# Expert weights of a mixture-of-experts block read as whole rows, with the pair loop unrolled

## The diff under test

Named by the new code's lines, all in `experts`:

- **Loads.** The ring has 8 slots of 12 KB per partition (96 KB in all, as before). A load of w1 or w3 is now 128 whole rows of 2816 columns, so a piece of contiguous memory is 11264 bytes. w2 comes in six loads of 3 x 128 rows and two of 2 x 128, with pieces of 4096 bytes as before. An expert takes 24 loads (8 x w1 and w3 in turn, then 8 x w2); before, a pair took 36. The order of the bytes changes: all of w1 and w3 of an expert, then all of its w2. The `w_out` halves cover three slots, so five expert loads start before the `w_out` product and three after it.
- **PE.** `up(e)` goes over the 8 row blocks outside and the 6 column blocks inside, with the sums of all six column blocks held in banks 0 to 5. The number and the shapes of these matmuls stay. The 22 transposes of an expert come together, in three groups (`TG`), and then all of `down`. The gather of the next pair stands between the transposes and `down` of the odd expert, the gate and slot matmuls at the same place of the even expert. The scatter of a pair goes two matmuls at a time between row blocks 2 to 5 of the next pair's first `up`, over two banks instead of three.
- **DVE and ACT.** DVE takes `down`'s sum out of PSUM and multiplies it by `g2` on the way (L1634; before, ACT copied). It adds each scattered piece directly to `h1` (L1609), so the accumulators, their clearing and the pass L1617, L1618 are gone. `hid` and `sg` lie in the mixer's old buffers.
- **`g2` and `final_g`** are broadcast during the top-k search, with POOL making the source tile (L1359), PE the matmuls (L1398) and ACT the copies (L1517).
- **The end.** ACT loads the square root's table ahead (L1542), squares and roots go by block of 128 tokens, DVE scales each block into `h2`, and four DMAs of 512 KB write the output.
- **Loops.** The 8 pairs are written out on every engine instead of looped.

```diff
-        SLOTS, OUTW = 6, 2
-        FCH = 6
-        STEPS = 2 * FCH
-        LOADS = 3 * STEPS
-        ring = m.sb("expert_ring", [P, SLOTS, KD * 512])
...
-        HB, TB, YB, MB = (0, 1), 2, (3, 4), (5, 6, 7)
+        TB, YB, SB = (6, 0, 1), 7, (6, 7)
+        GB_, RB = (2, 3), 4
...
+        W2 = [(0, 3), (3, 3), (6, 3), (9, 3), (12, 3), (15, 3), (18, 2), (20, 2)]
+        TG = [(0, 8), (8, 8), (16, 6)]
+        LOADS = 2 * KD + len(W2)
+        assert LOADS % SLOTS == 0
...
+            e, i = n // LOADS, n % LOADS
+            if i in (2 * KD - 2, 2 * KD - 1):
+                return sem("up_mm"), FB * (e + 1)
+            return slot_free, FREES * e + (i if i < 2 * KD else i - 2) + 1
...
-            with sp.Fori(0, NE // 2) as it:
-                for n, (kind, s_) in enumerate(loads):
-                    e, j = s_ // FCH, s_ % FCH
-                    w = width(j)
-                    sp.wait_ge(slot_free, it * LOADS + n + 1)
-                    if kind == "w2":
-                        src = t["exp_w2"][0, bass.ds(it * 2 + e, 1), j * 512:j * 512 + w, :].rearrange("a (f p) n -> p (a f) n", p=P)
-                        dst = slot(n)[:, 0:(w // P) * D].rearrange("p (f n) -> p f n", n=D)
-                    else:
-                        src = t["exp_" + kind][0, bass.ds(it * 2 + e, 1), :, j * 512:j * 512 + w].rearrange("a (k p) n -> p (a k) n", p=P)
-                        dst = slot(n)[:, 0:KD * w].rearrange("p (k n) -> p k n", k=KD)
-                    sp.dma_start(dst, src).then_inc(ring_in[(n + OUTW) % SLOTS], 16)
-            sp.wait_ge(sem("out_ok"), NL)
-            sp.dma_start(out[0].rearrange("(t p) d -> p t d", p=P), h1[:]).then_inc(out_s, 16)
-            sp.wait_ge(out_s, 16)
+
+            def load(n):
+                e, i = n // LOADS, n % LOADS
+                if i < 2 * KD:
+                    src = t["exp_w1" if i % 2 == 0 else "exp_w3"][0, e, (i // 2) * P:(i // 2 + 1) * P, :]
+                    dst = slot(n)[:, 0:DE]
+                else:
+                    f0, nf = W2[i - 2 * KD]
+                    src = t["exp_w2"][0, e, f0 * P:(f0 + nf) * P, :].rearrange("(f p) n -> p f n", p=P)
+                    dst = slot(n)[:, 0:nf * D].rearrange("p (f n) -> p f n", n=D)
+                sp.dma_start(dst, src).then_inc(ring_in[n % SLOTS], 16)
+
+            for n in range(OUTS, SLOTS):
+                load(n)
+            sp.wait_ge(sem("mix_mm"), 2 * NL)
+            for n in range(OUTS):
+                load(n)
+            for n in range(SLOTS, NE * LOADS):
+                sp.wait_ge(*freed(n - SLOTS))
+                load(n)
...
+                if e % 2 == 0:
+                    choose(e // 2)
+                elif e < NE - 1:
+                    gather(e // 2 + 1)
+                pe.wait_ge(sem("ys_ok"), 2 * e)
+                for g, (f0, nf) in enumerate(TG):
...
+            gather(0)
+            for e in range(NE):
+                up(e)
+                down(e)
+            for i in range(8):
+                scatter(NP - 1, i)
...
                                  posc[:, tt, :].unsqueeze(2).to_broadcast([P, NE, CAP]), ALU.is_equal).then_inc(sem("sel_ok"), 1)
-            for hf in range(2):
-                last = vv.memset(yacc[hf][:], 0.0)
-            link(last)
...
             v.wait_ge(sem("bcast_ok"), 5)
+
+            def add_out(q, i):
+                y = h1[:, i // 2, (i % 2) * 512:(i % 2) * 512 + 512]
+                v.wait_ge(sem("scatter_mm"), 8 * q + i + 1)
+                vv.tensor_tensor(y, y, ps[:, SB[i % 2], :], ALU.add).then_inc(sem("acc_ok"), 1)
...
+
             for tt in range(NL):
-                for hf in range(2):
-                    c = slice(hf * 512, hf * 512 + 512)
-                    link(vv.tensor_tensor(yacc[hf][:, tt, :], yacc[hf][:, tt, :], bc[:, 0, c], ALU.mult))
-                    last = vv.tensor_tensor(h1[:, tt, c], h1[:, tt, c], yacc[hf][:, tt, :], ALU.add)
-                last.then_inc(sem("final_h"), 1)
```

More of the change, by code:

```diff
@@ new lines, in _ @@
+            for n in range(OUTS, SLOTS):
[6 more added lines that the diff above has]
+                load(n)
+            for tt in range(NL):
+                sp.wait_ge(sem("out_ok"), tt + 1)
+                sp.dma_start(out[0, tt * P:(tt + 1) * P, :], h2[:, tt, :]).then_inc(out_s, 16)
+            sp.wait_ge(out_s, 16 * NL)
@@ L1368, in _ @@
             last.then_inc(sem("affT_mm"), 1)
+            for i in range(2):
+                pe.wait_ge(sem("brs_ok"), 4 + i)
+                for j in range(8):
+                    last = pe.matmul(ps[:, 4 + 2 * i + j // 4, (j % 4) * P:(j % 4 + 1) * P], brs[:, j, :], keep["brow"][:, :], start=True, stop=True)
+                last.then_inc(sem("bcast_mm"), 1)
             pe.wait_ge(sem("pos_ok"), 1)
@@ L1517, in _ @@
-            a.wait_ge(sem("final_h"), NL)
-            for tt in range(NL):
-                if tt:
-                    a.wait_ge(sem("square"), NL + tt)
-                a.activation(h2[:, 0, :], h1[:, tt, :], ACT.Square, accum_out=small[:, 5, tt:tt + 1]).then_inc(sem("square"), 1)
-            a.wait_ge(sem("square"), 2 * NL)
-            a.activation(small[:, 6, :], small[:, 5, :], ACT.Sqrt, scale=1.0 / D, bias=keep["eps"][:, 0:1]).then_inc(sem("root"), 1)
+            for i in range(2):
+                a.wait_ge(sem("bcast_mm"), 4 + i)
+                a.copy(bc[:, i, :].rearrange("p (b n) -> p b n", b=2), ps[:, 4 + 2 * i:6 + 2 * i, :]).then_inc(sem("bcast_ok"), 1)
```

323 lines of the change are left out of this document (162 added, 161 removed).

## What the kernel has to compute

```python
aff = jax.nn.softmax((h @ router_w).astype(F32), axis=-1)
gate, idx = lax.top_k(jnp.swapaxes(aff, 1, 2), cap)          # cap = 64 tokens per expert
xs = jax.vmap(lambda hb, ib: hb[ib])(h, idx)
hid = jax.nn.silu(jnp.einsum('becd,edf->becf', xs, w1)) * jnp.einsum('becd,edf->becf', xs, w3)
ys = jnp.einsum('becf,efd->becd', hid, w2) * gate[..., None].astype(h.dtype)
# ys is added back to the rows idx of a zero array; then h = h + g2 * that, and rmsnorm(h, final_g)
```

## Baseline

| | |
|---|---|
| median of 3 runs | 3069.97 us |
| the profiled execution's span | 3070.6 us |
| PE busy, share of the span | 2441.6 us, 80% |
| DVE, ACT, POOL busy | 691.2, 448.5, 279.8 us |
| bytes moved by DMA | 609.69 MB |
| expert loads | 240 of 2048 KB and 48 of 1024 KB |
| chain of waits that ended last: PE, DMA | 26%, 20% of the span |

### Profiler output for the unedited kernel

The page is one execution under the profiler, slowest core; times in us unless marked ns, Lnnn a source line. Parts: engine busy times, 40 slices in busy tenths (PEclk is TensorE's granted clock), DMA queues, the critical chain, the costliest instruction groups (busy, mean ns, idle before and its releaser), DMA issues.

```text
span 3070.6 us, 41742 instructions
## 1 busy us (share of the span) xinstructions
PE 2441.6 (80%) x16757; PEld 1374.6 (45%) x16757; DVE 691.2 (23%) x1246; ACT 448.5 (15%) x964; POOL 279.8 (9%) x472
## 2 busy tenths in 40 slices
PE   7999996638868778687848787978888787888874
PEld 7555663427648467385432232323223232322322
DVE  0110225545273262542240010101001010100103
ACT  1110002122133131221010010100001010100101
POOL 0000001026115042070000000000000000000000
PEclk9998896858759578587859898999999899999987
DMA  5112110000000000000518999999999999999993
GB/s 215 72 58 110 68 65 1 1 11 3 2 1 3 1 1 3 0 3 1 193 55 325 392 374 392 388 391 391 389 392 390 391 387 391 392 388 392 387 393 133
DMA packets 274124, 609.69 MB, mean 199 GB/s; under 512 B 7414, under 2 KB 41396, under 8 KB 274004
## 3 DMA queue, kind: packets, MB, share of 16 engines
q1 hardware_dynamic: 273140, 604.69, 52.8%
q0 software_dynamic: 864, 3.15, 0.3%
HBM read 605.72 MB, written 2.10 MB: 198 GB/s over the span
## 4 chain that ended last, share of the span: by engine, by line
PE 26%; DMA 20%; DVE 2%; ACT 1%; issue 1%; SPq 1%; ACTq 0%; DVEq 0%; POOL 0%; POOLq 0%
DMA expert_ring<-in_exp_w_dram 20%; PE moe_psum L1405 14%; PE moe_psum L1429 5%; PE moe_psum L1386 2%; PE moe_psum L1351 2%; PE moe_psum L1447 2%; SPq L1320 1%; ACT hidden_T L1501 1%; PE moe_psum L1363 0%; PE moe_psum L1417 0%; PE moe_psum L1343 0%; PE moe_psum L1392 0%; PE moe_psum L1390 0%; PE moe_psum L1453 0%; PE moe_psum L1357 0%
## 5 line engine op out<-in xcount | busy, mean ns | idle before, releaser
L1405 PE MATMUL moe_psum<-expert_ring,tokens_of_pair 128*64 128x512 f32 (+1 forms) x3072 | 676.6, 597 | 161.1 <-DMA expert_ring<-in_exp_w_dram 161.1
L1405 PEld LDWEIGHTS moe_psum<-expert_ring,tokens_of_pair 128*64 128x64 f32 x3072 | 240.6, 146 | 598.9 <-issue 450.1
L1429 PE MATMUL moe_psum<-expert_ring,hidden_T 128*64 128x512 f32 x1408 | 335.2, 617 | 64.5 <-ACT hidden_T L1501 45.5
L1603 DVE TENSOR_TENSOR hidden<-silu_out,moe_psum 64x512 f32<-64x512 f32 x96 | 62.0, 645 | 1148.0 <-ACT silu_out L1493 1148.0
L1493 ACT ACTIVATE silu_out<-moe_psum 64x512 f32<-64x512 f32 x96 | 53.2, 555 | 1129.7 <-PE moe_psum L1405 1129.7
L1429 PEld LDWEIGHTS moe_psum<-expert_ring,hidden_T 128*64 128x64 f32 x1408 | 100.7, 140 | 227.5 <-issue 171.8
L305 PE MATMUL front_psum<-xn_latent,w_ring 128*128 128x512 f32 (+1 forms) x384 | 180.9, 630 | 0.0
L267 PEld LDWEIGHTS front_psum<-silu_c,w_ring 128*128 128x128 f32 x768 | 132.6, 274 | 7.8 <-issue 7.6
L267 PE MATMUL front_psum<-silu_c,w_ring 128*128 128x2 f32 x768 | 131.8, 309 | 4.8 <-DMA w_ring<-in_mod_w_dram 4.8
L854 POOL TENSOR_TENSOR merge_a<-gram,merge_masks 64x256 f32<-64x256 f32 x144 | 110.8, 770 | 241.0 <-DVE gram L1178 223.6
L305 PEld LDWEIGHTS front_psum<-xn_latent,w_ring 128*128 128x128 f32 (+1 forms) x384 | 76.0, 200 | 93.8 <-issue 93.3
(11 more groups left out here) (363 smaller groups left out, 2521.9 us busy)
## 6 DMA issues: line engine op xcount, KB each, us to landing
expert_ring<-in_exp_w_dram SPq DMA_DIRECT2D x240, 2048.0 KB, 18.8
expert_ring<-in_exp_w_dram SPq DMA_DIRECT2D x48, 1024.0 KB, 16.6
w_ring<-in_mod_w_dram SPq DMA_DIRECT2D x12, 2048.0 KB, 8.0
w_ring<-in_w_in_dram SPq DMA_DIRECT2D x7, 2048.0 KB, 12.4
expert_ring<-in_w_out_dram SPq DMA_DIRECT2D x2, 2048.0 KB, 10.5
x_tokens<-in_x_dram POOLq DMA_DIRECT2D x4, 512.0 KB, 5.4
h_tokens<-in_x_dram SPq DMA_DIRECT2D x1, 2048.0 KB, 18.0
out_dram<-h_tokens SPq DMA_DIRECT2D x1, 2048.0 KB, 6.6
```

Of the source, the lines that this page charges most:

```text
L1405: last = pe.matmul(ps[64 * i:64 * i + 64, HB[s_ % 2], 0:w], xs[:, k, 64 * e:64 * e + 64], slot(n)[:, k * w:(k + 1) * w], start=(k == 0), s ...
L1429: last = pe.matmul(ps[64 * hf:64 * hf + 64, YB[e], :], hidT[:, 4 * j + f, :], slot(n)[:, f * D + hf * 512:f * D + hf * 512 + 512], start=( ...
L1603: vv.tensor_tensor(hid[:, s_ % 2, 0:w], sg[:, s_ % 2, 0:w], ps[64:P, HB[s_ % 2], 0:w], ALU.mult).then_inc(sem("hid_ok"), 1)
```

## Timing with the edit

Change in run time: -4.4%.

| | before | after |
|---|---|---|
| median | 3073.1 us (3067.4 to 3076.86, 4 runs) | 2936.58 us (2927.8 to 2943.31, 4 runs) |
| the profiled execution's span | 3070.6 us | 2933.6 us |
| expert loads | 240 of 2048 KB, 48 of 1024 KB | 256 of 1408 KB, 96 of 1536 KB, 32 of 1024 KB |
| the expert loop, GB/s | 390 | 419 |
| from the last expert landing to the end | 54.9 us (the prediction read 57.4 from the earlier trace rows, see below) | 20.6 us |

The ratio is 0.956, with a 95% interval of 0.9528 to 0.9593: 136 us less. The forecast was 2933 us.

A forecast was written before the change was run, and what follows sets the result against it. The expert loop was taken to go at the pace of the DMA transfers, not PE. Span 3070.6 - 97.5 - 3.6 - 35.4 = 2934.1 us, so a median of 2933 us; range 2905 to 2990 us, some 84%.

The forecast's parts named there:

- What bounds the kernel: Expert loop, 1390 us of the span: goes at the pace of the transfers; a faster PE would gain nothing.
- Term 1: Loads of w1 and w3: whole 11 KB rows take 423 ns instead of 470.6 ns each, -97.5 us.
- More loads: 384 expert loads instead of 288: at most 3 us, taken as 0; 8 us left over in the stream carried along.
- Term 2: Start of the load stream: first load 8.7 us earlier, less 5.1 us for fewer bytes loaded ahead, -3.6 us.
- PE keeps up: Expert loop: PE needs 139 us a pair against 164.6 us of transfers; first w2 slot free after 20.5 us, covered by 28.1.
- Term 3: From the last expert landing to the end of the span: 22.0 us instead of 57.4 us, -35.4 us.
- (a): Expert loads: long rows only reach the 4 KB rate, or PE is sometimes late; 2967 us, 18%.
- (b): Load queue: long rows are cut into pieces like today's, so the row gain is lost; 3031 us, 8%.
- (c): Expert loads: long rows are slower, 636 ns a row at the instruction fetches' pace; 3369 us, 4%.
- (f): Expert loads: long rows have no fixed part left, 414 ns a row, -19 us more; 2914 us, 6%.
- (d): `up`: PE becomes the bound through a lower clock after its waits, 222 us a pair; 3391 us, 3%.
- (e): Expert loads: each added load pays its fixed 1.5 us in the open, +144 us; 3077 us, 1%.

The follow-up runs named there:

- gather twice: Kernel after, with the gather of each later pair done twice on PE, 7.4 us more PE work a pair: 2941.35 us, ratio 0.9557.
- the old pieces: Kernel after, with w1 and w3 rows brought as five pieces of 2048 bytes and one of 1024, 640 expert DMAs: 3033.59 us, ratio 0.9866.
- the halves: Kernel after, with each w1 and w3 load made by two DMAs of 1408 columns, pieces of 5632 bytes: 2955.64 us, ratio 0.9619.
- long w2 rows: Kernel after, with w2 also read in contiguous pieces of 12288 or 8192 bytes instead of 4096: 2918.56 us, ratio 0.950.
- six slots: Kernel after, with six ring slots instead of eight: 2946.08 us, ratio 0.959.
- the new end alone: Kernel before, with only the new end (early broadcasts, adds into `h1`, squares by block, four stores), loads and order untouched: 3039.75 us, ratio 0.9894.

## Review

### Why the prediction was right, point by point

- **What bounds the kernel:** right. Slack in PE was worth nothing (gather twice), and every nanosecond of a row came through in the time.
- **Term 1, -97.5 us:** right. 423.4 ns for a row against 423, and 97.0 us in the median when the old pieces are put back, of which the stream has 91.9. I had chosen the line over the cautious bound (4 KB rate, 439.6 ns a row, -63 us), which the halves alone already beat (433 ns).
- **More loads, 0 to 3 us:** right; 640 DMAs as cheap as 288. The 8 us carried along were 10, since the stream of before ended at 3015.7 and not at 3013.2. In the kernel after 8.8 us are left over the prices of the rows. By the landings a load of long rows passes in 3.39 us and one of w2 in 3.84 or 2.55, and six loads out of 375 take 1.3 to 1.4 us more, which is 8.0 us. Each of the six lands 4 to 5 us behind the start of a 16 KB packet on the instruction queue, and with long w2 rows, six slots and the doubled gather it is again six loads, each 2.5 to 5 us behind such a packet. There are 43 such packets in that time, so most do no harm, and that they are the cause was not tested.
- **Term 2, the start, -3.6 us:** the size was off by 3.1 us. The gather started at 1597.01 as forecast but took 8.84 us instead of 10.15, and the first row block freed its slot 5.0 us after `up` began where I had put 6.5. The first new load left at 1611.5, not 1614.6.
- **The stream** from there to the last landing took 1301.5 us against 1297.5 (the forecast's last landing, 2912.1, less 1614.6): +4.0 us. Of these, 2.5 are the misread landing of before. Between the true landings it became 90.9 us shorter, against 92.4 forecast (97.5 less the 5.1 of the smaller lead).
- **PE keeps up:** right, with more room than I gave it. The first w2 slot came free 16.7 us after the last w3 landing instead of 20.5, mostly since the pause was 0.17 us and not 3. The scatters fit, but more closely than worked out: a block with its two scatters takes 6.79 us (2602.85 to 2609.64 in PE's timeline after) and not 6.6, as long as its two loads (6.775), and only the queued loads cover it.
- **Term 3, -35.4 us:** 20.6 us of tail instead of 22.0, but the tail of before was 54.9 us and not 57.4, so the term measured 34.3. That the new end alone gave just 35.4 us in the median is chance: 31.9 of them are in the tail, and a part of the start made up for the rest. Some 2 us of the shorter tail belong to w2 standing last.
- **The sum:** 2934.1 us of span against 2933.6. The differences of the start (-3.1), the stream (+4.0) and the tail (-1.4) nearly cancel, and the misread landing moves 2.5 us between the last two, so the half microsecond is luck. With that landing put right, each term was within some 3 us. The single execution that was profiled stands 1 us under the median, and the four ranged over 15 us.
- **Rivals:** (a), (b), (c) and (f) fall by 423.4 ns a row. (d) falls by the clock of 0.96 in the loop: the 1.8 us waits of `up` left it at 1.00, while the waits of 3.2 to 5 us between `down` and the next `up` did cost something (two blocks in 11.66 us instead of 9.9). The profile puts these down to "issue", but by the landings the block at 2589.35 starts 0.2 us behind that of its load. That is the pattern of the Trainium skill, "TensorE: Matmul & The Clock Gate", section "HAM oscillation", and in this kernel only after the long waits, as before; with the old pieces some waits of 2.6 us were followed by it too (a block of 6.38 us at 2590.01). (e) falls by the pieces and halves; its mechanism is real, but takes a queue that has run short.

### What to carry to other kernels

Where a stream of loads sets the pace, read the rate in fine stretches by the length of contiguous memory in each load. Two or three lengths give a price for a piece and a price for a KB, and the gain of longer rows can be worked out before anything is changed. Then ask of the compute side only whether it frees the buffers before the queued transfers run out: below that point its work is free; beyond it each microsecond counts in full, and each hole adds its restart, some 3 us here.
